# The MLP's elementwise work interleaved over two neighbouring pairs of up banks

### Which function is being tuned?

```python
def conv_ffn(h, w_up, conv_w, conv_b, w_down):      # h (2048, 1024), D_FF = 2816
    u = h @ w_up                                    # (2048, 2 * 2816)
    up = jnp.pad(u, ((0, 0), (CONV_WIDTH - 1, 0), (0, 0)))
    c = conv_b
    for i in range(CONV_WIDTH):                     # three taps
        c = c + up[:, i:i + S] * conv_w[i]
    a, g = c[..., :D_FF], c[..., D_FF:]
    return (jax.nn.gelu(a, approximate=True) * g) @ w_down
```

### What does the change do?

In both loops a round now holds the start of pair i (scalings and first taps) and the end of pair i-1 (other taps, gelu, product, split), interleaved, with one round more. VectorE also makes each round's low parts up to one unit less far than before.

```diff
-        ahead = lambda i: min(NU, AT["a", i] + PARTS)
+        ahead = lambda i: min(NU, AT["a", min(i, NF - 1)] + 3 * (i // NF) + PARTS)
...
             @block.scalar
-                for i in range(NF):
-                    tap(i, 0)
+                for i in range(NF + 1):
                     highs(min(ahead(i) + 1, NU))
-                    tap(i, 1)
+                    if i < NF:
+                        tap(i, 0)
+                    if i:
+                        gelu(i - 1)
                     highs(min(ahead(i) + 2, NU))
-                    gelu(i)
-                    mid_high(i)
+                    if i < NF:
+                        tap(i, 1)
+                    if i:
+                        mid_high(i - 1)
                     highs(min(ahead(i) + 3, NU))
                 highs(NU)
...
             @block.vector
-                for i in range(NF):
-                    up(i, 0)
+                for i in range(NF + 1):
+                    if i < NF:
+                        up(i, 0)
+                    if i:
+                        taps(i - 1, 1)
+                        taps(i - 1, 2)
+                    if i < NF:
+                        up(i, 1)
+                    lows(ahead(i))
+                    if i:
+                        product(i - 1)
                     lows(min(ahead(i) + 1, NU))
-                    up(i, 1)
-                    taps(i, 1)
+                    if i:
+                        mid_low(i - 1)
                     lows(min(ahead(i) + 2, NU))
-                    taps(i, 2)
-                    product(i)
-                    lows(min(ahead(i) + 3, NU))
-                    mid_low(i)
                 lows(NU)
```

### What does the profiler show before the change?

One profiled execution on the slowest core, in us unless ns is written; L12 is line 12 of the kernel. 1 busy time (PEld: TensorE's weight loads), 2 busy tenths in 40 slices (PEclk: granted clock), 3 DMA queues, 4 the chain that ended last, 5 costly groups with the idle time before them and its releaser, 6 DMA issues. The chain is left out here.

```text
span 843.5 us, 14819 instructions; the slowest of 8 cores (827.4 to 843.5 us)
## 1 busy us (share of the span) xinstructions
PE 660.3 (78%) x4696; PEld 622.5 (74%) x4696; DVE 441.0 (52%) x811; ACT 303.6 (36%) x531; POOL 57.9 (7%) x116
## 2 busy tenths in 40 slices
PE   1775698989889999986486679769887778787762
PEld 1575698989879999975476568759887777787762
DVE  2686436667565666451111131666566555656564
ACT  3623322322221322103143245654443444344433
POOL 1313111011010210013000000000000000000000
PEclk9979679989898999987688788788999999999997
DMA  7565413314231231119955851651444444444401
GB/s 168 178 215 181 120 42 102 105 55 125 52 106 46 99 114 52 39 64 208 217 118 132 193 125 33 225 155 42 122 138 127 142 132 145 131 137 138 126 1 50
DMA packets 52786, 99.12 MB, mean 118 GB/s; under 512 B 5000, under 2 KB 36136, under 8 KB 50344
## 3 DMA queue, kind: packets, MB, share of 16 engines
q1 hardware_dynamic: 50296, 95.26, 40.2%
q10 hardware_dynamic: 2416, 2.92, 1.1%
HBM read 81.94 MB, written 16.22 MB: 116 GB/s over the span
## 5 line engine op out<-in xcount | busy, mean ns | idle before, releaser
L1582 DVE TENSOR_TENSOR all_parts<-all_raw,all_parts 128x1024 fp32r<-128x1024 f32 x61 | 74.4, 1225 | 73.4 <-ACT all_parts L1506 73.4
L1048 PE MATMUL kv_v<-all_parts,kv_x_hi 128*128 128x260 f32 x512 | 89.3, 298 | 11.3 <-POOL kv_fox_q L709 7.1
L1048 PEld LDWEIGHTS kv_v<-all_parts,kv_x_hi 128*128 128x128 f32 x512 | 74.2, 198 | 12.3 <-issue 11.8
L1273 ACT ACTIVATE fox_prob<-fox_scores,attention_negF 128x130 f32<-128x130 f32 (+1 forms) x128 | 53.6, 424 | 81.1 <-PE fox_scores L1354 47.4
L146 PE MATMUL kv_k<-kv_x_hi,all_parts 128*128 128x256 f32 x256 | 80.2, 313 | 0.0
L1369 PE MATMUL fox_o<-fox_prob,all_parts 128*128 128x260 f32 (+1 forms) x256 | 79.6, 400 | 0.0
L1353 PE MATMUL fox_scores<-fox_q_hl,all_parts 128*128 128x130 f32 (+1 forms) x128 | 57.8, 451 | 25.7 <-DMA all_parts<-k_parts 25.7
L147 PE MATMUL kv_k<-kv_x_lo,all_parts 128*128 128x256 f32 x256 | 76.3, 298 | 0.0
L148 PE MATMUL kv_k<-kv_x_hi,all_parts 128*128 128x256 f32 x256 | 76.1, 297 | 0.0
L146 PE MATMUL mlp_units<-mlp_h_hi,all_parts 128*128 128x260 f32 x192 | 58.6, 305 | 16.7 <-DVE mlp_h_lo L1617 7.0
L146 PE MATMUL mlp_y<-mlp_m_hi,all_parts 128*128 128x256 f32 x168 | 48.3, 288 | 26.2 <-DVE all_parts L1582 25.6
(11 more groups left out here) (248 smaller groups left out, 1756.6 us busy)
## 6 DMA issues: line engine op xcount, KB each, us to landing
all_raw<-w_a SPq DMA_DIRECT2D x22, 512.0 KB, 3.8
all_raw<-w_g SPq DMA_DIRECT2D x22, 512.0 KB, 4.0
all_raw<-w_down SPq DMA_DIRECT2D x22, 512.0 KB, 3.7
all_parts<-k_parts SPq DMA_DIRECT2D x21, 512.0 KB, 11.0
all_raw<-xT SPq DMA_DIRECT2D x8, 1024.0 KB, 5.1
all_raw<-w_own SPq DMA_DIRECT2D x10, 512.0 KB, 10.2
v_all<-all_raw SPq DMA_DIRECT2D x16, 260.0 KB, 2.1
k_parts<-kv_k_hi SPq DMA_DIRECT2D x16, 256.0 KB, 2.2
```

Source lines behind the costliest of these rows:

```text
L1048: i = nc.tensor.matmul(ps_v[:, e, 0:VH], x[:, b % 2, k, t * P:(t + 1) * P], w[:, k, e * VH:(e + 1) * VH], start=first, stop=last)
L1273: nc.scalar.activation(prob[:, u % RING, cols], ps_s[:, u % BANKS, 0:Q - cols.start], ACT.Exp, scale=SCALE, bias=negF[:, t, h:h + 1]).then ...
L1582: nc.vector.tensor_tensor(w_lo[n % PARTS], raw[:, n % RAWS], w_hi[n % PARTS].bitcast(F32), ALU.subtract).then_inc(w_lo_done, 1)
```

### How long did it take before?

| | |
|---|---|
| median of 3 runs | 853.02 us (847.55, 853.02, 872.52) |
| profiled execution: its own time | 845.36 us |
| its span on the slowest core (core 2) | 843.5 us |
| spans of the 8 cores | 827.4 to 843.5 us |
| mean granted TensorE clock of the cores | 0.896 to 0.904 |
| core 2: TensorE / VectorE / ScalarE busy | 660.3 / 441.0 / 303.6 us (78% / 52% / 36%) |
| DMA, mean over the span | 118 GB/s |

### What did the forecast say?

The prediction took the handing over between ScalarE and VectorE as the bound; 18 steps falling from 11.4 to TensorE's 9.0 us, 43 us less, were to take about 850 us to 808 us, range 797 to 829.

### What happened to the run time?

The edit saved 7.9% of the run time.

| | before | after |
|---|---|---|
| median of the first comparison | 862.77 us (4 runs, 847.55 to 873.77) | 783.42 us (4 runs, 780.45 to 785.28) |
| profiled execution: time, span | 845.36, 843.5 us | 785.28, 783.5 us |
| spans of the 8 cores | 827.4 to 843.5 us | 767.4 to 783.5 us |
| granted TensorE clock | 0.896 to 0.904 | 0.886 to 0.900 |

The ratio is 0.921, with a 95% interval of 0.9134 to 0.9287. The median of before holds executions in which one die ran at a lower clock; the ratio leaves them out.

A forecast was written before the change was run, and what follows sets the result against it.

The forecast's parts named there:

- No engine bounds the kernel; the handing over between ScalarE and VectorE does.: Third to last-but-one pair of up banks: VectorE and ScalarE wait on each other, 38.7 and 39.7 us in 120 us.
- It puts work of the neighbouring pair, whose inputs are ready, where each engine would have stood waiting: In VectorE's and ScalarE's loops: taps behind the first scaling, gelu behind the first tap; VectorE's step near 7 to 8 us.
- TensorE sets the step.: In the 18 steps: VectorE's step falls below TensorE's need, so TensorE's 9.0 us for a pair's 72 matmuls decides.
- 7 to 8 were predicted: VectorE's step after the change: its busy 6.7 us plus handovers, some 7 to 8 us.
- 18 steps of 11.4 become 18 of 9.0, 43 us less: Between VectorE's second scalings at 605.39 and 810.80 us: steps shorten from 11.4 to 9.0 us, 43 us less in all.
- the tail, and the first pairs, stay: Outside the 18 steps: the tail and the first pairs, called already quicker, were to keep their time.
- A TensorE that is busy nearly all the time is granted a lower clock.: Strongest way to no gain: TensorE's clock at 0.79 makes the step 11.4 us, the kernel about 849 us.
- I expect no new wait: TensorE: low parts come one unit later, but five prepared units lie ahead of it, so no new wait.
- The wait for a weight transfer: Risk at the higher transfer rate: this wait, or a clock between the two, makes 815 to 828 us possible.

The follow-up runs named there:

- the change without the lag: Changed kernel with low parts again made up to the same unit as the high parts in that slot, pairs still shifted: 781.95 us, ratio 0.925.
- the lag alone: Kernel before with VectorE making each low part one unit later in its loop than ScalarE makes the high part, pairs not shifted: 782.97 us, ratio 0.9253.
- the order alone: Kernel before with high parts ahead of the taps, VectorE's scalings and taps before its first low part, no pair shift, low parts not delayed: 786.12 us.

### Why was the prediction wrong on the size and right on the limit?

**The main cause.** In the kernel before, each low part of the weights on VectorE waited for a high part that ScalarE had only just made. ScalarE came to it only after a tap, or after the gelu and its half of the split, which in turn waited for VectorE's scaling, taps and product. Three such high and low parts, one after the other, took 6.9 us of a step of 11.55 us, and TensorE, which needs 8.59 us, waited for the low parts. What pays is that high part and low part no longer stand in one chain. Letting the low parts come one unit after the high ones did it by itself (783.0 us), and so did, without that lag and without a shift, making the high parts ahead of the taps and the low parts behind them (786.1 us), against 846 before and 783.4 with the change.

**"No engine bounds the kernel; the handing over between ScalarE and VectorE does."** Right. VectorE stood idle for 4.8 us of a step (1.80 + 0.46 + 0.47 + 0.41 + 1.62), and 3.9 of them were waits for high parts; the rest, which the prediction put down to the same wait, ended on a tap and on the gelu. With a single handover taken out, by scaling the second bank ahead of the low part instead of behind it, the step fell from 11.55 to 10.10 us and the time to 822.0 us.

**"It puts work of the neighbouring pair, whose inputs are ready, where each engine would have stood waiting."** This step failed as the cause. With the pairs shifted on both engines and every other instruction left in its slot, the kernel took 843.3 us, a ratio of 0.9973 (0.9943 to 1.0004), and the step stayed at 11.54 us. The waits for high parts, 38.7 us in 120 us, which the prediction itself named, weren't waits for a result of the same pair: moving the weight splits was enough to end them, with no shift (786.1 us). Once the splits are moved, the loop is 8.23 us long and already shorter than TensorE's step, so a shift has nothing left to gain. What stays open is whether the taps and the gelu of the neighbour, placed where the engines waited, would give a part of the gain with the splits left where they were; that was not run.

**"TensorE sets the step."** Right. It was busy 40.00 of 40 us, and four kernels end at 782 to 786 us though VectorE's own loop, its step less its waits for TensorE, differs among them: 6.5 us in the change (7 to 8 were predicted), 7.1 in the change without the lag, 7.5 with the lag alone and 8.23 with the order alone, all under TensorE's 8.59.

**"18 steps of 11.4 become 18 of 9.0, 43 us less", and "the tail, and the first pairs, stay".** This is the sum that put the time outside the range. The stretch from the start of TensorE's third up bank to its last down matmul holds 64 units of 24 matmuls. It took 247.3 us (579.68 to 826.95 us) on the slowest core of before and 184.1 us (582.71 to 766.80 us) on that of after, 63.2 us less. The sum measured its 18 steps between two scalings on VectorE, at 605.39 and 810.80 us. The same two scalings of the kernel after are:

```profile
599.57 0.42 DVE L1647 TENSOR_TENSOR mlp_u<-mlp_units,mlp_inv 128x260 f32<-128x260 f32 x1
...
747.37 0.43 DVE L1647 TENSOR_TENSOR mlp_u<-mlp_units,mlp_inv 128x260 f32<-128x260 f32 x1 [0.86 <-PE mlp_units L148]
```

| stretch | before | after | less |
|---|---|---|---|
| start of the third up bank to the first of these scalings | 25.71 us | 16.86 us | 8.85 us |
| the 18 steps | 205.41 us | 147.80 us | 57.61 us |
| from there to the last down matmul | 16.15 us | 19.43 us | -3.28 us |

- The 18 steps gave 57.6 us and not 43. Fifteen of them last 8.59 us, so the 9.0 was too long: a pair was priced at 72 matmuls of 0.125 us, and they come every 0.119 us. That is 18 x 0.41 = 7.4 us. The 0.125 came from 320 matmuls in 40 us of another stage, in which TensorE still idled 1.7 us, whose matmuls are in part of other shapes, and of which some records may be missing. The trace of before had the better figure: two neighbouring matmuls of the MLP's own units lie 0.12 us apart there.
- The other three steps, the first ones, last 5.44, 5.52 and 8.04 us after the change, 6.8 us less than three steps of 8.59 us. VectorE waits for no bank before the scalings that end the first two; it is catching up with TensorE there. The sum gave 9.0 us to each.
- The first pairs, which the sum had left as they were, gave 8.9 us. The stretch behind the 18 steps grew by 3.3 us.

The banks begin 3.0 us later on the core of after and the tail behind the last down matmul is 0.2 us longer, which gives the 60.0 us between the two spans. Beside that, the base had been taken at 850 us where later runs of the kernel before give 846, and 850 less 43 is 807 and not 808.

The first pairs were called quicker already, and so left alone. But TensorE was waiting there too, and it lost more than the wait. These are windows of the kernel before, and then of the kernel after; behind the length stand the busy us and instructions of TensorE's matmuls, its weight loads, VectorE, ScalarE and GpSimd, then TensorE's granted clock, the DMA's busy share and GB/s:

```profile
590.00:595.00 5.00, 4.40 (x37) 4.19 (x35) 1.87 (x5) 3.07 (x4) 0.00 (x0) 1.00 0.52 163
595.00:600.00 5.00, 2.98 (x14) 3.02 (x15) 3.79 (x7) 2.04 (x3) 0.00 (x0) 0.68 0.38 110
```

```profile
590.00:595.00 5.00, 5.00 (x44) 5.00 (x43) 3.77 (x9) 3.35 (x5) 0.00 (x0) 1.00 0.78 289
595.00:600.00 5.00, 5.00 (x44) 5.00 (x43) 4.88 (x10) 3.28 (x7) 0.00 (x0) 1.00 0.39 125
```

In the kernel before the second pair's banks were scaled only at 596.34 and 596.68 us, and TensorE waited 2.6 us for a bank:

```profile
597.02 0.56 PE L146 MATMUL mlp_units<-mlp_h_hi,all_parts 128*128 128x260 f32 x1 [2.62 <-DVE mlp_u L1643]
```

When it went on it did so at 1.2 GHz (0.22 us from matmul to matmul) for about 3 us, which shows as a clock of 0.68 in the second window. After the change the second pair's banks are scaled at 590.91 and 592.84 us, and there is neither wait nor slow clock: 88 matmuls in these 10 us where there were 51.

**"A TensorE that is busy nearly all the time is granted a lower clock."** This was named as the strongest way to no gain, and it didn't come to pass. At 40.00 of 40 us busy the granted clock was 1.00 in every window from 600 to 720 us. The 0.79 with which it was priced belonged to a stretch in which TensorE was busy for 33.6 of 40 us, so with gaps. The Trainium skill, page "TensorE: Matmul & The Clock Gate", section "What's actually happening", says that activity is what releases the throttle; by that rule filling gaps doesn't lower the clock, and the trace agrees, with 1.00 in the full stretch and 0.68 in the window with the stall.

**"I expect no new wait" for the later low parts.** Right: TensorE waits for nothing between 580 and 620 us, and is busy without a gap from there to 720 us, with 186 to 193 GB/s of transfers. The wait for a weight transfer, which was named as a risk, didn't come either.

### What carries over to other kernels?

When two engines take turns at every step of a loop, write down for one step which instruction each wait ends on, and look for work that isn't part of the data chain but stands in it because of program order: here splits of weights for which no engine had to wait for a transfer. Let the consumer of such a side product run one item behind its producer before restructuring the loop; three changed lines gave what the whole change gave. Then size the gain by the next limit in its own stage, from the cadence of that engine's instructions there, and over all of its work in the stage, start and end included.

### What did the runs show of the hardware?

- A TensorE stream of 128x128 weights against 256 to 260 columns, each matmul with its own weight load, ran for 160 us without a gap and at full clock at 0.119 us a matmul. The Trainium skill, page "TensorE: Matmul & The Clock Gate", section "Back-to-back issue gap", gives N/2.4 + 2.5 ns as the isolated gap, which for 260 columns makes an estimate of 111 ns, and warns that a stream with weight loads is set by both operations; the trace has 119 ns for such a stream, so the measured figure decides.
- One wait of 2.6 us in a stream that had run at full clock was followed by matmuls 0.22 us apart, which is the 1.2 GHz level.
- The DMA of all eight cores moved 174 to 197 GB/s each between 640 and 680 us of the profiled execution, and TensorE was busy 40.00 of 40 us at a clock of 1.00 on every one of them.
